# One kernel, eight cores: which stages of the post-processing are woven into the attention loop

**Profile.** One profiled execution on the slowest core, in us unless ns is written; L12 is line 12 of the kernel. 1 busy time (PEld: TensorE's weight loads), 2 busy tenths in 40 slices (PEclk: granted clock), 3 DMA queues, 4 the chain that ended last, 5 costly groups with the idle time before them and its releaser, 6 DMA issues.

```text
span 7501.6 us, 74852 instructions; the slowest of 8 cores (7453.0 to 7501.6 us)
## 1 busy us (share of the span) xinstructions
PE 5401.8 (72%) x25310; PEld 2113.0 (28%) x25310; DVE 1916.7 (26%) x2927; ACT 3388.0 (45%) x4301; POOL 319.2 (4%) x533
## 2 busy tenths in 40 slices
PE   5776667877777866777766777667866667888663
PEld 2222222233123421233112332112321112333343
DVE  2221222232313222132311323112332112333211
ACT  1450106521772177522777217775247876112131
POOL 0000000000000000000000000000000000000001
PEclk7787778888888878987888888889878889897655
DMA  5335642234112321124110340111331111332456
GB/s 134 80 86 141 150 122 60 63 108 129 26 37 104 131 54 30 54 104 127 26 31 25 108 144 20 33 32 55 115 90 34 28 25 59 108 127 90 151 125 229
DMA packets 240300, 636.59 MB, mean 85 GB/s; under 512 B 125152, under 2 KB 144928, under 8 KB 194880
## 3 DMA queue, kind: packets, MB, share of 16 engines
q0 software_dynamic: 187536, 478.29, 23.8%
q1 hardware_dynamic: 52400, 153.51, 5.8%
HBM read 632.47 MB, written 91.65 MB: 97 GB/s over the span
## 4 chain that ended last, share of the span: by engine, by line
PE 52%; ACT 21%; DMA 13%; issue 8%; DVE 6%; ACTq 0%; DVEq 0%; SPq 0%; POOLq 0%
PE P L186 50%; ACT attT L207 14%; ACT L207 4%; DMA slot<-wall 4%; PE P L190 2%; DVE bufA L210 2%; DMA wsc<-slot 2%; ACT arena L207 2%; DMA stg<-ck 1%; DMA vp<-kvstg 1%; DVE arena L226 1%; DMA slot<-wsc 1%; DMA stg<-xp 1%; DMA Vp<-vp 1%; DVE attT L210 1%
## 5 line engine op out<-in xcount | busy, mean ns | idle before, releaser
L186 PE MATMUL P<-bufA,slot 128*128 128x512 bf16 (+2 forms) x8720 | 2035.6, 386 | 221.1 <-DVE bufA L217 85.9
L207 ACT ACTIVATE attT<-P 128x1024 bf16<-128x1024 f32 (+4 forms) x1860 | 1675.4, 908 | 830.0 <-PE P L186 772.0
L186 PE MATMUL P<-attT,cb 128*128 128x512 bf16 (+4 forms) x3720 | 1178.6, 404 | 663.0 <-ACT attT L207 661.3
L210 DVE TENSOR_TENSOR attT<-attT 128x1024 bf16<-128x1024 bf16 (+4 forms) x930 | 576.7, 620 | 2466.9 <-ACT attT L207 2466.6
L186 PEld LDWEIGHTS P<-bufA,slot 128*128 128x128 bf16 x8720 | 824.3, 103 | 1351.8 <-issue 616.2
L207 ACT ACTIVATE attT<-attT 128x1024 bf16<-128x1024 bf16 (+4 forms) x930 | 868.8, 934 | 9.4 <-DVE attT L210 9.2
L207 ACT ACTIVATE arena<-P 128x512 bf16<-128x512 f32 (+4 forms) x598 | 347.2, 586 | 1071.7 <-PE P L186 1019.8
L207 ACT ACT_TABLE_LOAD x283 | 363.1, 1283 | 979.5 <-PE P L186 965.3
L186 PE MATMUL P<-arena,slot 128*128 128x512 bf16 (+1 forms) x3168 | 667.2, 371 | 105.7 <-DMA slot<-wall 79.8
L186 PE MATMUL P<-qT,KT 64*128 64x512 bf16 (+2 forms) x2496 | 391.8, 344 | 365.2 <-ACT attT L207 338.3
L186 PEld LDWEIGHTS P<-attT,cb 128*128 128x128 bf16 x3720 | 236.9, 100 | 1156.6 <-issue 1145.0
(11 more groups left out here) (71 smaller groups left out, 2160.7 us busy)
## 6 DMA issues: line engine op xcount, KB each, us to landing
slot<-wsc POOLq DMA_DIRECT2D x280, 1024.0 KB, 5.2
slot<-wsc POOLq DMA_DIRECT2D x128, 704.0 KB, 5.0
slot<-wall POOLq DMA_DIRECT2D x37, 1024.0 KB, 8.9
wsc<-slot SPq DMA_DIRECT2D x35, 1024.0 KB, 4.0
stg<-xp SPq DMA_DIRECT2D x64, 512.0 KB, 3.8
stg<-ck SPq DMA_DIRECT2D x64, 384.0 KB, 3.2
yp<-stg SPq DMA_DIRECT2D x32, 512.0 KB, 2.7
Vp<-cv POOLq DMA_DIRECT2D x12, 960.0 KB, 9.2
```

Of the source, the lines that this page charges most:

```text
L186: return self.add("pe", lambda e: e.matmul(out.ap, lhsT.ap, rhs.ap, start=start, stop=stop, **kw), reads=[lhsT, rhs] + ([] if start else [ ...
L207: return self.add("act", lambda e: e.activation(out.ap, in_.ap, func, **kw), reads=reads, writes=writes)
L210: return self.add(eng, lambda e: e.tensor_tensor(out.ap, in0.ap, in1.ap, op), reads=[in0, in1], writes=[out])
```

**Timings so far.**

- time, median of 3 runs: 7568.49 us (7477.03 to 7842.84)
- the profiled execution: 7503.17 us, its span 7501.6 us
- TensorE busy: 5401.8 us (72%)
- ScalarE busy: 3388.0 us (45%), 363.1 us of it in 283 table loads
- VectorE busy: 1916.7 us (26%)
- chain that ended last: TensorE 52%, ScalarE 21%, DMA 13%, issue 8%, VectorE 6%
- granted TensorE clock, mean of the core: 0.821 of full speed

**Reference program.**

```python
def stick_breaking(q, k, v, q_pos, k_pos):
    z = jnp.einsum('bqhd,bkhd->bhqk', q, k, preferred_element_type=jnp.float32) * SB_SCALE
    causal = k_pos[None, :] < q_pos[:, None]
    log_keep = jnp.where(causal, jax.nn.log_sigmoid(-z), 0.0)
    log_rest = lax.cumsum(log_keep, axis=3, reverse=True) - log_keep
    a = jnp.where(causal, jnp.exp(jax.nn.log_sigmoid(z) + log_rest), 0.0)
    return jnp.einsum('bhqk,bkhd->bqhd', a.astype(v.dtype), v)

def swiglu(h, w_gate, w_up, w_down):
    return (jax.nn.silu(h @ w_gate) * (h @ w_up)) @ w_down
...
        m_p = memory_attention(qm_p, mk_p, mv_p)
        y_p = y_p + jnp.concatenate([o_p, m_p], axis=-1) @ w_out[l]
        y_p = y_p + swiglu(rmsnorm(y_p, g_ffn[l]), w_gate[l], w_up[l], w_down[l])
```

**Patch.** Each yield of a post-processing stage outside the FFN's matmuls, and of the FFN's own norm, is turned negative. `interleave` takes a negative yield as "go on with this generator": it starts with the second generator, keeps on with it until an FFN yield comes, and sets its account equal to the first one's. FFN yields are weighed with 3 instead of 4. The banks are set as before.

```diff
--- before.py
+++ after.py
@@ -860,7 +860,8 @@
         return TK(arena_ap[:, f * 512:f * 512 + n], [("az", f)])
 
     def ffn(n, gi, base_gu, base_dn):
-        yield from rmsnorm(n, gi)
+        for v in rmsnorm(n, gi):
+            yield -abs(v) - 1e-6
         for i in range(11):
             sl = wget(P_PASS + base_gu + i)
             for k in range(2):
@@ -1081,35 +1082,45 @@
                     kp[s * 512:(s + 1) * 512, :], vp[s * 512:(s + 1) * 512, :],
                     lambda p, s=s: qm0v(s % 2, p, 0, 512), track_vp=True)
 
+    def solo(gen):
+        for v in gen:
+            yield -abs(v) - 1e-6
+
     def post_gen(s):
-        yield from load_x(xp[s * 512:(s + 1) * 512, :], blocks4)
-        yield from mem_attention([(0, 512, mk_p(0), mv_p(0))],
-                                 lambda p, c0, c1, p0, p1, s=s: qm0v(s % 2, p, c0, c1, p0, p1))
-        yield from out_proj_residual(512, PASS_L0_OUT,
-                                     cat_fn=lambda c, s=s: catS(s % 2, c, c + 1) if c < 6 else bA(c, c + 1, 0, 512))
+        yield from solo(load_x(xp[s * 512:(s + 1) * 512, :], blocks4))
+        yield from solo(mem_attention([(0, 512, mk_p(0), mv_p(0))],
+                                      lambda p, c0, c1, p0, p1, s=s: qm0v(s % 2, p, c0, c1, p0, p1)))
+        yield from solo(out_proj_residual(512, PASS_L0_OUT,
+                                          cat_fn=lambda c, s=s: catS(s % 2, c, c + 1) if c < 6 else bA(c, c + 1, 0, 512)))
         yield from ffn(512, G_FFN0, PASS_L0_GU, PASS_L0_DN)
-        yield from layer1_mix(512, blocks4)
-        yield from mem_attention([(0, 512, mk_p(1), mv_p(1))], lambda p, c0, c1, p0, p1: qTv(6 + p, c0, c1, p0, p1))
-        yield from out_proj_residual(512, PASS_L1_OUT)
+        yield from solo(layer1_mix(512, blocks4))
+        yield from solo(mem_attention([(0, 512, mk_p(1), mv_p(1))], lambda p, c0, c1, p0, p1: qTv(6 + p, c0, c1, p0, p1)))
+        yield from solo(out_proj_residual(512, PASS_L1_OUT))
         yield from ffn(512, G_FFN1, PASS_L1_GU, PASS_L1_DN)
-        yield from final_out(512, blocks4, yp[s * 512:(s + 1) * 512, :])
-
-    def interleave(ga, gb, scale_b=float(os.environ.get("DEV_SCALEB", "4.0"))):
+        yield from solo(final_out(512, blocks4, yp[s * 512:(s + 1) * 512, :]))
+
+    def interleave(ga, gb, scale_b=float(os.environ.get("DEV_SCALEB", "3.0"))):
         ta = tb = 0.0
         a_alive = b_alive = True
+        solo_b = True
         set_banks([5, 6, 7])
         while a_alive or b_alive:
-            if a_alive and (not b_alive or ta <= tb):
+            if b_alive and (solo_b or not a_alive or tb < ta):
+                try:
+                    v = next(gb)
+                    solo_b = v < 0
+                    if not solo_b:
+                        tb += v * scale_b
+                    else:
+                        tb = ta
+                except StopIteration:
+                    b_alive = False
+            else:
                 try:
                     ta += next(ga)
                 except StopIteration:
                     a_alive = False
                     set_banks(range(8))
-            else:
-                try:
-                    tb += next(gb) * scale_b
-                except StopIteration:
-                    b_alive = False
         set_banks(range(8))
 
     proj(0)
```

**Effect.** The edit cost 3.6% of the run time.

The change makes the kernel slower: 1.036 times the kernel before, with a 95% interval of 1.031 to 1.042. The executions that this rests on ended at 7475 to 7489 us before and at 7722 to 7796 us after, 7480 and 7750 us on average.

A forecast was written before the change was run, and what follows sets the result against it. The prediction took ScalarE's Exp, Ln, Exp chain in attention to set the pace; +250 us for gate and up chunks, -10 for down chunks, 0 for outside stages and +20 for banks were summed as +250, giving 7790 us, range 7580 to 7960.

The forecast's parts named there:

- ScalarE's chain sets the pace: Prompt tile's attention: Exp, Ln, Exp fill a full step of 3.00 us; woven gate and up chunks add 1.88 us, alone 0.87.
- 350 more gate and up chunks: Attention of the seven tiles: the change moves about 350 more chunks of four gate and up matmuls into it.
- +250 us for them: Added gate and up chunks: 350 x 1.0 = +350 us, taken as +250 since denser chunks hide behind table loads.
- The stages outside the FFN: Up to the first gate matmul: 52 us alone, 32 us woven in, but alone they partly fill the wait for V: about 0.
- their 3 banks instead of 8: Later stages outside the FFN run in 3 banks instead of 8: +20 us.
- more down chunks: About 155 more down projection chunks move into the attention of the tiles: about -10 us.
- The step from the sum to the forecast: Whole kernel: from a summed change of +250 us to a forecast end time of 7790 us.
- The strongest other way: Gate stretches: dense matmuls raise the clock, chunks run inside ScalarE's time, eager stages fill seams; 7350 us; 0.12 for over 2% faster.

**Why the prediction was right in its mechanism and too small in its number.**

The main cause of the measured outcome: the change weaves 86 more Silus of the FFN into the attention's Exp, Ln, Exp chain, and each needs a table load to it and one back. Loads went from 283 to 455. With Exp put in the Silu's place in both, so that no table is switched, the median core of the changed kernel ended at 7024 us and that of the kernel before at 7041: the whole loss of 3.6% (270 us by the slowest core, 239 by the median one) is gone, and 17 us more.

**ScalarE's chain sets the pace, and gate and up chunks (of four matmuls) cost more woven in than alone: right.** With the switch gone, an attention step beside the same matmuls took 3.43 us instead of 4.36, and a chunk added 0.75 us instead of 1.92. With all gate and up matmuls taken out of the attention the kernel took 7179 us beside 7482. ScalarE isn't all of it: even without the switch a woven chunk adds nearly what it takes alone, 0.87 us.

**350 more gate and up chunks: right.** 86 Silus at four chunks each are 344.

**+250 us for them, cut down from +350 because denser chunks would hide behind the loads: right in kind, a little too low.** By the kernels with and without the table switch, the loads cost the changed kernel 680 us and the kernel before 424, so the change brought 256 us of them by the median core, and 290 by the slowest: 3.0 to 3.4 us for each added Silu. The price does fall with denser chunks: with the FFN weighed 3 instead of 4 and nothing else changed, a woven chunk added 1.71 us instead of 1.92, and without the table switch 0.72 to 0.75 either way. The hiding is only in part: in the pause of two loads TensorE works 1.5 us and idles 2.2, and its next four matmuls take 1.91 us instead of 1.02, since the granted clock has gone down to 1.2 GHz. A load that holds ScalarE for 1.41 us costs the kernel 1.76 to 1.98.

**The stages outside the FFN, run through without going back to the attention, 0, their 3 banks instead of 8 +20, more down chunks -10: a little too high.** All that isn't table loads came to -17 us, where these terms give +10. That is a sum of parts, which were not measured singly. The terms together are +260, which the prediction wrote as +250; the measured rise lies between 239 and 270 us. That it fits so well is luck in part, as the terms miss to opposite sides.

**The step from the sum to the forecast, 7790 us: the one that failed.** 7790 less the sum is 7540 us for the kernel before, and no execution of it that was on record ended there: they ended at 7477, 7568 and 7843 us. From their median of 7568 us to 7790 it is only 222 us, a ratio of 1.029, just under the interval of 1.031 to 1.042. Against the median of ten, 7660 us, it is 130 us and 1.017, less than half of the measured 1.036. The runs showed 7480 us in place of the 7540 and a rise of 270 us in place of those 222 and 130. With the terms as they were, 7480 + 250 = 7730 us is a ratio of 1.033. So the size that was missed is the base; the mechanism and its price held.

**The strongest other way, 7350 us by a clock that rises in the gate stretches from 0.85 to 0.98: it didn't come.** With denser chunks the clock there was 0.86 to 0.90 (weight 3 alone), against 0.83 to 0.86 before. It does rise to 1.00 once the table switch is gone: what held it down was the pauses, and the density of the matmuls moved it by some 0.03. With idle functions of the loads' length in their place it was 0.90.

The Trainium skill, "ScalarE: Activation LUTs", section "Rules for kernel authors", says to group functions by table set and finish one set before switching; the runs agree, with 3.0 to 3.4 us for each Silu that is put between Ln and Exp. The same page, section "What ACT_TABLE_LOAD costs", gives about 1283 ns for a load, which the trace agrees with (1283), and about 1380 ns of drain behind it, 2.66 us for each switch. Here two switches held ScalarE for 2.83 us together, 1.41 us each, so on that engine the measurement decides against the 2.66; what a load cost the whole kernel, 1.76 to 1.98 us, lies between.

**What to carry to other kernels.**

Before work is woven into a loop that another engine paces, count what it puts on that engine, the table switches first: here gate and up matmuls with their Silu lose by it (1.92 us a chunk of four woven in, 0.87 alone), and the same matmuls with a function of the loaded table don't (0.75). Kept out of the loop, with the down projection alone woven in, they gave 7179 us for 7482. If such a function has to go in, weave more matmuls beside it: with the weight 3 for 4 a chunk came to 1.71 us. Take a pause in a chain at more than its length (1.48 us for idle functions of 1.284), because the granted TensorE clock falls behind it. Forecast a change as a ratio, so that an error in the time before doesn't enter it. To test such a cause, put a function of the loaded table in the place of the foreign one, in both kernels: if the difference goes, it was the table.

**What the runs showed of the hardware that was not expected.**

- A table load of 1.283 us cost the kernel 1.76 to 1.98 us, and an idle function of 1.284 us in the same place 1.48 us.
- The cost of a load depends on what stands beside it: with denser matmuls around the same Silus a chunk with its share of two loads added 1.71 us instead of 1.92.
- Functions in a row on ScalarE overlap by about 0.1 us; across a table load they don't, so it holds the engine for 1.41 us.
- With the loads gone the granted clock in the gate and up stretch went from 0.85 to 1.00, with the same matmuls in the same order.
